# A hybrid decoder step on one core: gate products moved between sequences, the output gate's rows by transfers, value products by branches

**Profiler page.** One profiled execution on the slowest core, in us unless ns is written; L12 is line 12 of the kernel. 1 busy time (PEld: TensorE's weight loads), 2 busy tenths in 40 slices (PEclk: granted clock), 3 DMA queues, 4 the chain that ended last, 5 costly groups with the idle time before them and its releaser, 6 DMA issues.

```text
span 729.2 us, 14057 instructions
## 1 busy us (share of the span) xinstructions
PE 682.8 (94%) x5765; PEld 484.9 (67%) x5765; DVE 380.2 (52%) x704; ACT 238.3 (33%) x649; POOL 154.3 (21%) x302
## 2 busy tenths in 40 slices
PE   2999999999999899998999999999999999899996
PEld 1997897999567686555656666666667676564442
DVE  2887786785434311327566675654244444341553
ACT  1021134224000010025656656614334343743212
POOL 7740222200005330000253633402222210000000
PEclk9999999999999999999999999999999999759998
DMA  9999988510040123005520015536656663511121
GB/s 234 332 373 350 376 335 309 198 41 1 1 135 15 59 86 96 0 1 184 214 109 1 2 47 190 163 139 219 233 185 230 217 243 122 206 25 46 58 81 64
DMA packets 39458, 108.00 MB, mean 148 GB/s; under 512 B 6403, under 2 KB 19762, under 8 KB 39299
## 3 DMA queue, kind: packets, MB, share of 16 engines
q1 hardware_dynamic: 28934, 56.05, 22.5%
q0 software_dynamic: 9280, 50.34, 19.6%
q10 hardware_dynamic: 1181, 0.72, 0.4%
HBM read 101.80 MB, written 11.55 MB: 155 GB/s over the span
## 4 chain that ended last, share of the span: by engine, by line
PE 83%; DVE 8%; ACT 5%; issue 2%; DMA 1%; POOL 1%; POOLq 0%; ACTq 0%; DVEq 0%
PE ps L991 17%; PE ps L1184 9%; PE ps L1491 8%; PE ps L1149 7%; PE ps L1321 7%; PE ps L1402 3%; PE ps L1210 3%; PE ps L1259 3%; PE ps L1386 3%; PE ps L1234 3%; PE ps L1334 2%; ACT probs L1709 2%; DVE peak L2149 2%; PE ps L1347 2%; PE ps L939 2%
## 5 line engine op out<-in xcount | busy, mean ns | idle before, releaser
L991 PE MATMUL ps<-xd,w 128*128 128x192 f32 (+1 forms) x512 | 94.8, 329 | 0.6 <-DVE xd L1898 0.5
L991 PEld LDWEIGHTS ps<-xd,w 128*128 128x128 f32 x512 | 85.4, 192 | 2.5 <-DVE xd L1898 2.3
L1890 DVE STREAM_TRANSPOSE xt<-cache 128x768 f32<-128x768 f32 x64 | 62.3, 974 | 28.2 <-PE ps L991 23.3
L1321 PE MATMUL ps<-zw,hT 128*128 128x256 f32 x256 | 63.6, 388 | 3.2 <-ACT z_gate L1746 2.2
L1184 PE MATMUL ps<-wcols,hT 128*128 128x384 f32 (+1 forms) x192 | 65.4, 497 | 0.0
L1898 DVE TENSOR_TENSOR xd<-xt 128x768 f32<-128x768 f32 x64 | 58.9, 920 | 2.7 <-PE ps L991 2.7
L2149 DVE TENSOR_REDUCE peak<-ps 128x2 f32<-128x1024 f32 (+3 forms) x48 | 39.5, 824 | 33.6 <-PE ps L1213 33.6
L1491 PE MATMUL ps<-w_o,mixT 128*128 128x512 f32 x128 | 56.7, 602 | 0.0
L991 PE MATMUL ps<-xt,w_both 128*128 128x192 f32 x256 | 54.5, 336 | 0.8 <-DVE xt L1890 0.8
L1709 ACT ACTIVATE probs<-ps,peak 128x512 f32<-128x512 f32 (+3 forms) x96 | 49.8, 526 | 15.3 <-DVE peak L2149 15.2
L641 POOL DMA_INDIRECT kv_rows<-in_cache_slc_kv,quad_i x32 | 30.2, 944 | 108.6 <-PE ps L1402 103.1
(11 more groups left out here) (371 smaller groups left out, 1080.7 us busy)
## 6 DMA issues: line engine op xcount, KB each, us to landing
wcols<-in_w_ada SPq DMA_DIRECT2D x6, 2048.0 KB, 12.4
win_rows<-in_state_win_kv SPq DMA_DIRECT2D x8, 768.0 KB
out<-in_state_win_kv SPq DMA_DIRECT2D x1, 6048.0 KB
zw<-in_w_in SPq DMA_DIRECT2D x4, 1024.0 KB, 6.5
wcols<-in_w_in SPq DMA_DIRECT2D x2, 1536.0 KB, 9.3
w_o<-in_w_out SPq DMA_DIRECT2D x1, 3072.0 KB, 11.8
w<-in_phi_w SPq DMA_DIRECT2D x16, 128.0 KB, 4.8
x_rows<-in_x_prompt SPq DMA_DIRECT2D x1, 2048.0 KB, 16.9
```

The costliest lines, as they stand in the source:

```text
L991: last = pe.matmul(out, w[:, k, :], x[:, k * G:(k + 1) * G, 0:width], start=(s == 0 and k == 0), stop=(s == JP - 1), skip_group_check=True)
L1321: last = pe.matmul(ps[:, 6, 0:ZW], hT[:, c, t * P:(t + 1) * P], zw[zb % 2][:, c, :], **flags)
L1890: dve.transpose(xt[n % NXT][:].rearrange("p x e (s c) -> p (e s) x c", c=32), rows).then_inc(rows_turned, 1)
```

**Starting point.**

- device time, 3 runs: median 732.21 us (731.64 to 732.29)
- the profiled execution: 730.93 us, its span 729.2 us
- busy: PE, DVE, ACT, POOL: 682.8, 380.2, 238.3, 154.3 us
- chain that ended last: PE 83%, DVE 8%, ACT 5%, issue 2%, others less
- DMA: 108.00 MB, mean 148 GB/s

**Computes.**

```python
ada = silu(c) @ w_ada + b_ada;  shift, scale, gate = split(ada, 3)     # one row for the prompt, one per sequence
h = rmsnorm(x, norm_w) * (1 + scale) + shift;  z = h @ w_in
pool_o = per_group_linear(trailing_means(u) - u) * pool_scale          # 256 columns
# sparse attention, 12 heads of 64 in 3 groups: compressed blocks (an MLP over 32 rows),
# selected blocks, sliding window; each branch has its own keys, values and softmax
o = g0 * o_compressed + g1 * o_selected + g2 * o_window                # 768 columns
m = concat(rmsnorm(pool_o) * silu(zp), rmsnorm(o) * silu(zn))
y = rmsnorm(x + gate * (m @ w_out), final_norm)
```

**Change tried.**

- Prompt attention: the probabilities have four buffers in place of two. The value products of an s = 0 unit wait for its partner; then one product takes both heads (256 columns moving), and the two branches go to the two column halves. Turning and weighing read the new layout.
- Input projection: the first `column_sums` come at job 2, the turning of `xp` six jobs sooner.
- Gate jobs: two per sequence, three in sequence 6; sequence 7 has jobs 17 and 18, and job 19 comes in the output stage after tile 0's turning.
- The output gate: `turn_gate` turns its 9 rows at the start of stage 4, VectorE copies them to unused rows of `z_gate`, SP stores them (once `load_z(1)` is issued) and loads them back spread over partitions, 17 transfers ahead of the wait for `w_o[0]`. `norm_row` is loaded after the last gate job.
- Tile 0: its pool product comes ahead of the scores of sequence 7 and is copied out; squares, root and `mixed_rows` are made in sequence 7. ScalarE's Silus of tiles 0 and 1 stay in sequence 7; those of tiles 2 and 3 and of the new rows come in the output stage (n == 2).
- GpSimd no longer makes the two selection matrices of `gate_slot`.

```diff
+        probs_t += [at(f"probs_t{u}", [P, 2, NT, P], R_Z + u * 8 * NT * P) for u in (2, 3)]
...
-            z_solid.append([k, k + 1] if k % (NT + 1) == NT and k + 1 < NZ else [k])
+            z_solid.append([k, k + 1] if b == DB - 2 else [k])
             k = z_solid[b][-1] + 1
-            z_split.append([k] if k < NZ else [])
+            z_split.append([k])
...
+        def pool_out(t):
+            return ps[:, 6, PW:2 * PW] if t == 0 else ps[:, 0, 0:PW]
```

SyncE:

```diff
                         load_z(1)
+                        sp.wait_ge(gate_copied, 2)
+                        sp.dma_start(gate2_dram, z_gate[NS:NS + NB, NT, :]).then_inc(gate_stored, 16)
...
                     if n == DB - 3:
+                        sp.wait_ge(gate_stored, 16)
+                        sp.dma_start(gate_all[:], gate2_dram[0:1, :].to_broadcast([P, D])).then_inc(output_rows_in, 16)
+                        for half in range(2):
+                            for q in range(DB):
+                                at0 = half * NS + q * TS
+                                sp.dma_start(gate_new[at0:at0 + TS],
+                                             gate2_dram[1 + q:2 + q, half * D // 2:(half + 1) * D // 2].to_broadcast([TS, D // 2]))\
+                                    .then_inc(output_rows_in, 16)
                         sp.wait_ge(pt_used, (DB - 2) * NCH + 4)
                         sp.dma_start(w_o[0][:], w_o_in_rows[:, 0:6]).then_inc(w_o_in, 16)
...
+            sp.wait_ge(z_done, NZ)
+            sp.dma_start(norm_row[:], final_norm.rearrange("(a n) -> a n", a=1).to_broadcast([P, D])).then_inc(output_rows_in, 16)
```

TensorE, value products and stage 4:

```diff
-                else:
-                    if s == 0:
-                        pe.wait_ge(heads_out, full_upto[n] // 2)
-                        pe.wait_ge(cmp_added, 2 * cmp_upto[n])
+                elif s == 1:
+                    pe.wait_ge(heads_out, full_upto[n] // 2 - 1)
+                    pe.wait_ge(cmp_added, 2 * cmp_upto[n])
                     for k in range(t + 1):
-                        for h in range(2):
-                            v0 = s * KV + KV // 2 + g * d
-                            last = pe.matmul(ps[h * d:(h + 1) * d, 6, s * P:(s + 1) * P], kv[:, k, v0:v0 + d],
-                                             probs_t[n % 2][:, h, k, :], start=(k == 0), stop=(k == t))
+                        for branch in range(2):
+                            v0 = branch * KV + KV // 2 + g * d
+                            last = pe.matmul(ps[branch * d:(branch + 1) * d, 6, 0:2 * P].rearrange("p (h q) -> p h q", h=2),
+                                             kv[:, k, v0:v0 + d], probs_t[(n - 1 + branch) % 4][:, :, k, :],
+                                             start=(k == 0), stop=(k == t))
...
+            def turn_gate(c):
+
+                for k in range(4):
+                    last = pe.transpose(ps[0:NB, 4 + c, k * P:(k + 1) * P], ada_t[:, 2 * KC + 4 * c + k, :], ident[:])
+                last.then_inc(gate_turned, 1)
+
+            turn_gate(0)
+            turn_gate(1)
             pe.wait_ge(chosen_made, 1)
             open_banks(0)
...
+                if b == DB - 1:
+                    pe.wait_ge(z_out, z_solid[b][0])
+                    pool_tile(0)
                 sample_scores(b)
+                if b == DB - 1:
+                    pe.wait_ge(pool_copied, 1)
                 for k in z_solid[b]:
                     gate_steps(k, 0, KC)
...
-                    if b == DB - 1:
-                        gate_slot(c)
...
-                else:
-                    pe.wait_ge(seq_exp, DB * EXPS)
-                    pool_tile(0)
                 sample_values(b, NCH - 1)
+            pe.wait_ge(seq_exp, DB * EXPS)
```

TensorE, output stage:

```diff
                 if t == 1:
+                    gate_steps(NZ - 1, 0, KC)
                     pe.wait_ge(w_o_in, 32)
...
-                        pe.wait_ge(gate_copied, NCH)
+                        pe.wait_ge(z_out, NZ)
```

VectorE, copies of the jobs:

```diff
-                if e == 1 and j == XP_AT:
+                if e == 1 and j == XP_AT - 6:
...
-                if e == 1 and j == first_job[1]:
+                if e == 1 and j == 2:
                     column_sums(0)
```

ScalarE, sequence 7 and output stage:

```diff
                     own_step.done(act.activation(z_gate[:, 0], z_gate[:, 0], ACT.Silu))
-                    for t in range(1, NT):
-                        act.activation(z_gate[:, t], z_gate[:, t], ACT.Silu)
-                    act.activation(osq[:, 0:NW], nsa[:, 0, :], ACT.Square, accum_out=ostat[:, 0, 1:2]).then_inc(osums, 1)
+                    act.activation(z_gate[:, 1], z_gate[:, 1], ACT.Silu)
+                    own_step.done(act.activation(osq[:, 0:NW], nsa[:, 0, :], ACT.Square, accum_out=ostat[:, 0, 1:2]))
+                    act.wait_ge(pool_copied, 1)
+                    act.activation(osq[:, 0:PW], mixed_rows[0][:, 0:PW], ACT.Square, accum_out=ostat[:, 0, 0:1]).then_inc(osums, 1)
+                    act.wait_ge(omeans, 1)
+                    act.sqrt(orstd[:, 0, 0:2], orstd[:, 0, 0:2]).then_inc(oroots, 1)
                 act.wait_ge(seq_peaks, 2 * b + 1)
...
+                    if n == 2:
+                        copy_gate(NZ - 1)
+                        act.wait_ge(z_out, NZ)
+                        act.activation(z_gate[:, 2], z_gate[:, 2], ACT.Silu)
+                        act.activation(z_gate[:, 3], z_gate[:, 3], ACT.Silu)
+                        own_step.done(act.activation(z_gate[0:NS, NT], z_gate[0:NS, NT], ACT.Silu))
```

VectorE, stage 4 (the five copies of `gate_slot`'s results and their waits go as well):

```diff
+            for c in range(2):
+                dve.wait_ge(gate_turned, c + 1)
+                dve.tensor_copy(z_gate[NS:NS + NB, NT, c * 512:(c + 1) * 512], ps[0:NB, 4 + c, :]).then_inc(gate_copied, 1)
             dve.wait_ge(stored, 16 * N_STORED)
...
             for b in range(DB):
+                if b == DB - 1:
+                    dve.wait_ge(pool_values, 1)
+                    dve.tensor_copy(mixed_rows[0][:, 0:PW], pool_out(0)).then_inc(pool_copied, 1)
+                    row_means(0)
                 dve.wait_ge(seq_scores, b + 1)
...
-                    own_step.done(dve.reciprocal(orstd[:, 0, 1:2], orstd[:, 0, 1:2]))
+                    own_step.done(dve.reciprocal(orstd[:, 0, 0:2], orstd[:, 0, 0:2]))
```

More of the change, by code:

```diff
@@ L1267, in turn_heads @@
                 pe.wait_ge(heads_weighed, j)
-                for s in range(2):
-                    last = pe.transpose(ps[:, 7, s * P:(s + 1) * P], heads_t[j % 2][:, s, :], ident[:])
+                for h in range(2):
+                    last = pe.transpose(ps[:, 7, h * P:(h + 1) * P], heads_t[j % 2][:, h, :], ident[:])
                 last.then_inc(heads_turned, 1)
@@ L1410, in pool_tile @@
             def pool_tile(t):
-                rows = P if t < NT else NS
+                rows, out = P if t < NT else NS, pool_out(t)
                 for m in range(PW // P):
                     mix = uT[:, m, t * P:(t + 1) * P] if t < NT else mix_seq[:, m, :]
-                    last = pe.matmul(ps[0:rows, 0, m * P:(m + 1) * P], mix, pool_bd[:, m, :], start=True, stop=True)
+                    last = pe.matmul(out[0:rows, m * P:(m + 1) * P], mix, pool_bd[:, m, :], start=True, stop=True)
                 last.then_inc(pool_values, 1)
-            def gate_slot(c):
-                if c == 0:
-                    pe.wait_ge(z_out, NZ)
-                else:
-                    pe.wait_ge(gate_copied, c)
-                if c < 2:
-                    for k in range(4):
-                        last = pe.transpose(ps[0:NB, 6, k * P:(k + 1) * P], ada_t[:, 2 * KC + 4 * c + k, :], ident[:])
-                    last.then_inc(gate_turned, 1)
-                elif c < 4:
-                    pe.matmul(ps[:, 6, :], sel_prompt[:], gate_bc[:, (c - 2) * 512:(c - 1) * 512], start=True, stop=True)\
-                      .then_inc(gate_spread, 1)
-                else:
-                    for n in range(2):
-                        last = pe.matmul(ps[n * NS:(n + 1) * NS, 6, :], sel_seq[:], gate_bc[:, n * 512:(n + 1) * 512],
-                                         start=True, stop=True)
-                    last.then_inc(gate_spread, 1)
+            def turn_gate(c):
[4 more added lines that the diff above has]
+            turn_gate(1)
             pe.wait_ge(chosen_made, 1)
@@ L1716, in _ @@
                     kind, g, m, t, s = units[n - 3]
-                    done = full_upto[n - 3] + 2 * cmp_upto[n - 3]
+                    done = full_upto[n - 3] // 2 + 2 * cmp_upto[n - 3]
                     if kind == "cmp":
@@ L2315, in _ @@
                             last = dve.tensor_tensor(y[:, half * 512:(half + 1) * 512], ps[own, 3 + n % 2 * 2, :],
[L2316 removed]
+                                                     gate_new[own], ALU.mult)
                     own_step.done(last)
@@ L2337, in _ @@
             dve.wait_ge(projected, NT + 1)
-            own_step.done(dve.tensor_tensor(y[:, right], ps[:, 4 + u * 2, :], gate_all[:, 0, right], ALU.mult))
+            own_step.done(dve.tensor_tensor(y[:, right], ps[:, 4 + u * 2, :], gate_all[:, right], ALU.mult))
```

78 lines of the change are left out of this document (25 added, 53 removed).

**After the run.** The kernel now needs 3.6% less time.

The changed kernel takes 705.63 us (median of 4 runs, 703.69 to 706.95); the kernel before took 731.92 beside it (4 runs, 731.21 to 732.29): a ratio of 0.964, 95% interval 0.9615 to 0.9664. 709.1 was forecast, with 702 to 720 as the range. The two profiled executions differ by 25.7 us (730.93 and 705.21, span 703.5); the forecast against the same execution was 23.1.

What follows compares the result with a forecast made beforehand. TensorE was taken to bound the kernel, through its queue's length, its idle time and its low clock. Terms summing to -23.1 us from the profiled 730.93, plus 1.28 for the median, gave 709.1 us; range 702 to 720.

Steps and rivals of the forecast that it cites:

- first weight sums: Input projection: TensorE's wait of 1.34 us for VectorE's first sums goes when they are made earlier; -1.3 us.
- prompt rows: Input projection: the 3.25 us wait for turned prompt rows and the low clock behind it go; -5.0 us.
- values by branches: Prompt attention: 24 value batches in place of 48 save 3.6 us, shorter wait for the heads' copy 1.4; -5.0 us.
- turning of the gate rows: Ahead of the first gate jobs: eight added turns by TensorE cost +1.1 us.
- sequences 1 to 5: Fewer or split gate jobs shorten sequence 1 by 2.2 us, 3 by 3.2 and 5 by 2.2.
- sequences 6 and 7, to the projection: Sequence 6 gains a third job, +2.2 us; sequence 7 to the first projection shortens from 33.1 to 23.7, -9.4.
- first projection: Start of the first projection: half of its 2.7 us at the low clock level may go; -0.6 us.
- new falls of the clock: Sequences 1 and 3: two low stretches of 3.4 us, each costing half, discounted for chance; +2.5 us.
- rival A: Clock falls in sequence 1 or 3, or again in 7, and stays low for a sequence; 718 us, chance 0.20.
- D: Clock stays low through the sequences from sequence 1's first turn, some 9 us each; all seven 772 us, chance 0.06.
- E: Sequences don't get shorter, ScalarE's copies and gathers set their length; -5.4 becomes +2.2, 717 us, chance 0.08.
- C: Prompt attention: weight loads of the value products were in the chain; 9 us less, 700 us, chance 0.03.

Runs made afterwards that it cites:

- e1: Changed kernel with the value products as before: a batch at every step, two heads on the column halves; 709.76 us.
- e2_rows_and_sums_back: Changed kernel with the prompt rows turned where they were and the first weight sums with the second block, as before; 713.36 us.
- e7_values_first: Changed kernel with the value batch ahead of the compressed unit's turning, in the two steps where that unit is turned behind other units; 704.07 us.
- e4_jobs_spread: Changed kernel with gate jobs laid out as before (three in sequences 1, 3 and 5), gate rows still by transfers; 711.70 us.
- e6: Changed kernel with all of a value batch's first-branch products ahead of the second branch's, in place of taking turns; 713.55 us.
- e9_small_products: e4_jobs_spread plus unused nine-row products and turnings of nine-row tiles between the turns of sequence 7; 719.35 us.
- e0: The changed kernel run again with no edit; 704.57 us.
- e5: Changed kernel with each value product of 256 columns as two of 128, 480 records in the same 24 batches; 706.45 us.

**Why the prediction was right.**

Measured between the two profiled executions, beside the forecast of each step:

| step | forecast | measured |
|---|---|---|
| first weight sums | -1.3 | -1.25 |
| prompt rows | -5.0 | -5.20 |
| low stretch at the start of the prompt attention | 0 | +0.9 |
| values by branches | -5.0 | -3.9 (-3.2 by e1) |
| turning of the gate rows | +1.1 | +1.0 |
| sequences 1 to 5 | -7.6 | -9.2 |
| sequences 6 and 7, to the projection | -7.2 | -7.0 |
| first projection | -0.6 | -1.0 |
| new falls of the clock | +2.5 | 0 |
| sum | -23.1 | -25.7 |

*Weight sums and prompt rows* went as worked out, and e2_rows_and_sums_back shows the two edits, undone together, to be the cause.

*Values by branches* gave 3.2 us by e1's trace, where 5.0 were forecast; of the 3.9 between the traces, 0.7 is before's low stretch at 425 us. Three errors offset each other in part. A batch was priced at 0.15 us from two batches of the chain; it costs 0.21, so the products gave 5.4 (36.6 less 31.2) in place of 3.6, and the heads' wait fell by 2.7 in place of 1.4. What failed is the sentence that the other waits "find as much work ahead of them as now". That holds inside a group of heads, where they are unchanged. Where a group begins, the step that turns the compressed unit has no value batch ahead of it any more, and VectorE's chain for that unit shows: +2.1 us there (L1239). Against e1's trace, other turnings and products wait 1.7 more, most of it at the attention's end (against before's it is 2.6, since its low stretch took up a wait). e7_values_first gets 1.9 of all this back.

*Sequences 1 to 5*: 3 and 5 gained 3.3 and 2.4 us as forecast, and lost them again in e4_jobs_spread; sequences 1 and 2 gained 3.5 together where 2.2 were forecast. The rest was a single pause among the scores of sequence 2, here in the waits view of before, which no wait of the program explains and which the trace after hasn't to that length:

```profile
PE ps L1372 <- issue: 1.5, 1, 1.5
```

The traces of e6 and e7 have one of 0.6 us at the same products of sequence 2, so it is no part of the change's gain. Its cause was not tried.

*Sequences 6 and 7* lasted 44.6 us (585.90 to 630.47) in place of 51.6. The whole job covers the wait (0.23 in place of 1.99), and VectorE's maximum was not late. The mechanism was right, but its largest piece had a cause that the forecast didn't name: by e4_jobs_spread the wait makes the clock fall for 6.8 us, by e9_small_products it is the small products of the former gate rows, with nine rows, that hold it low up to the projection. To take them out was worth more there than to hold the jobs back: from the last score to the projection it took 29.9 us before (625.34 to 655.20), 20.96 without them and with the old layout (tile 0's work stays early there), 19.80 with both edits.

*First projection*: -1.0 in place of -0.6. The low stretch reached 1.9 us into it (granted clock 0.50 from 655.20 to 657.10, 1.00 behind), where the prediction read 2.7 from the end of its window; all of it went.

*New falls*: rival A's place was right and its price not. In sequence 1 the clock fell in 4 of the 7 profiles of kernels with that wait (e0, e5, e6, e7), each time for 3.4 us, which made e0's sequence 1.4 us longer than after's; never for a sequence. That the trace after has none is chance, and the 2.5 was about three times what it costs on average (4/7 of 1.4). Sequence 3, the other place that the prediction named, kept the clock in all of them. Rivals D and E are out, C by e5_values_by_head.

Part of the sum is chance: before's trace had the pause of 1.5 us and the stretch at 425 us (0.7), after's the longer low stretch at the start of the attention (0.9 the other way). Without them the two traces differ by some 24.4 us. So the sum of 23.1 was near in part by luck: the values were forecast 1.8 us too large, and the new falls 2.5 us too dear, and these go opposite ways.

Of the 25.2 us between the medians of e0_after_again and before, 11.9 are left at full clock; the other 13 are, by that bookkeeping, withheld cycles. The forecast had some of them in its terms for the prompt rows, sequence 7 and the projection, without adding them up.

**What to carry to other kernels.**

Read the granted clock beside the busy time before pricing a stretch: here about half of the gain was withheld cycles, most of them behind waits of 2 to 3 us, and the cheapest cure was real work in the wait and no small products behind it. When batches are merged, look at the steps where the merged one no longer stands, first of all where a loop's groups change. When a list of jobs is shifted, follow it to its end: a wait taken from one place can return at another.

**What the runs showed of the hardware.**

- The low stretches ahead of the kernel's end (granted clock 0.50, the 1.2 GHz level) lasted 3.4 or 6.8 us in nearly every place, and 27 to 28 us only where small products of nine rows stood behind the wait (before and e9_small_products), with TensorE shown as busy for 24.4 of 27.3 us.
- Most began at a wait of 2.0 to 3.3 us. One did not: at 425 us of before TensorE had been busy for 9.41 of the last 10 us.
- Low stretches come and go by chance with the same program: single runs of before went from 721.9 us at a mean clock of 0.988 to 734.0 at 0.970, and e9_small_products split into 713 and 718 to 724 us.
- Value products that follow each other on different column halves take 31.2 us, on the same half 39.6, with the same records.
